# A hybrid decoder layer with 64 experts: a fifth gate and up slot, a loop body of 20 experts, VectorE's whole down rests, five channel pieces first

## The edit

Gate and up weights get five slots in place of four. The fifth lies in the memory of the shared expert's sum, and is first loaded when that sum has been stored; down keeps four. The loop has two turns of 20 experts, with four experts written out ahead of it and 20 behind it. VectorE makes the whole rest of down; GpSimd makes none. TensorE computes five channel pieces ahead of the first memory logits (three before), and the order of the bank fills and of ScalarE's emptying follows. Eight roundings (the upper four rows of blocks of the output weights and of the mix) go from ScalarE to GpSimd.

```diff
...
 SLOTS = 4
+GU_SLOTS = 5
 AHEAD = 4
-UNROLL = 8
+UNROLL = 20
+TURNS = 2
 SKEW = 640
...
     + [("qT", 2), ("qT", 3)] + [("ql", h) for h in range(H)]
-    + [("qm", 0), ("qm", 1), ("gc", 0), ("ml", 0, 0), ("ml", 0, 1), ("hc", 0), ("ml", 1, 0), ("ml", 1, 1), ("gb", 0)]
-    + [("ml", 2, 0), ("ml", 2, 1), ("gc", 1), ("ml", 3, 0), ("ml", 3, 1), ("hc", 1)]
-    + [("pmT", b, m) for b in (0, 1) for m in range(MB)] + [("gb", 1)]
+    + [("qm", 0), ("qm", 1), ("gc", 0), ("hc", 0), ("gb", 0), ("ml", 0, 0), ("ml", 0, 1), ("gc", 1)]
+    + [("ml", 1, 0), ("ml", 1, 1), ("ml", 2, 0), ("ml", 2, 1), ("hc", 1), ("ml", 3, 0), ("ml", 3, 1), ("gb", 1)]
+    + [("pmT", b, m) for b in (0, 1) for m in range(MB)]
     + [("pmT", b, m) for b in (2, 3) for m in range(MB)] + [("yc", j) for j in range(2)]
...
     w_lo = [at(f"w_lo{s}", 24 * s, 24 * KB // 4, dt=F32R) for s in range(SLOTS)]
+    fifth = at("fifth", 112, 4096)
+    fifth_lo = at("fifth_lo", 112, 4096, dt=F32R)
     sh_sg = at("sh_sg", 168, FE)
...
     mix_his, mix_los = sem("mix_his"), sem("mix_los")
+    wo_high_his, mix_high_his = sem("wo_high_his"), sem("mix_high_his")
     root1 = sem("root1")
-    gu_loaded = [sem(f"gu_loaded{s}") for s in range(SLOTS)]
+    gu_loaded = [sem(f"gu_loaded{s}") for s in range(GU_SLOTS)]
     d_loaded = [sem(f"d_loaded{s}") for s in range(SLOTS)]
...
     gu_his, gu_los = sem("gu_his"), sem("gu_los")
-    d_his, d_lo_v, d_lo_p = sem("d_his"), sem("d_lo_v"), sem("d_lo_p")
+    d_his, d_lo_v = sem("d_his"), sem("d_lo_v")
     hT_padded = sem("hT_padded")
...
     Wgu_lo, Wd_lo = zip(*[weights(w) for w in w_lo])
+    Wgu += (fifth[:, :].rearrange("p (g k f) -> p g k f", g=2, k=DK),)
+    Wgu_lo += (fifth_lo[:, :].rearrange("p (g k f) -> p g k f", g=2, k=DK),)
         return view[:, :, 4 * j:4 * j + 4, :]
+
+    def gu_slot(n):
+
+        return (2, 3, 0, 1, 4)[n % GU_SLOTS]
+
+    def gu_count(turn, n):
+
+        return turn * (UNROLL // GU_SLOTS * 32) + (n // GU_SLOTS + 1) * 32
...
+    turn = [0]
+
     def run_experts(eng, step):
+        turn[0] = 0
         for e in range(AHEAD):
             step(e, e, first=e == 0)
-        with eng.Fori(0, (E - 2 * AHEAD) // UNROLL) as i:
+        with eng.Fori(0, TURNS) as i:
+            turn[0] = i
             for n in range(AHEAD, AHEAD + UNROLL):
                 step(i * UNROLL + n, n)
-        for e in range(E - AHEAD, E):
-            step(e, e % UNROLL, last=e == E - 1)
+        turn[0] = TURNS
+        for e in range(AHEAD + TURNS * UNROLL, E):
+            step(e, e - TURNS * UNROLL, last=e == E - 1)
...
         def load_first(e):
-            s = (e + 2) % SLOTS
-            load_gu(e, s, gu_loaded[s])
-            load_d(e, s, d_loaded[s])
+            load_gu(e, gu_slot(e), gu_loaded[gu_slot(e)])
+            load_d(e, (e + 2) % SLOTS, d_loaded[(e + 2) % SLOTS])
...
-        with sp.Fori(1, E // SLOTS) as i:
-            for n in range(SLOTS):
-
-                s = (n + 2) % SLOTS
-                sp.wait_ge(gu_summed, i * SLOTS + (n + 1 - SLOTS))
-                load_gu(i * SLOTS + n, s, gu_loaded[s])
-                sp.wait_ge(down_summed, (i * SLOTS + (n + 1 - SLOTS)) * 2)
-                load_d(i * SLOTS + n, s, d_loaded[s])
-
+        sp.wait_ge(acc_stored, 16 * TB)
+        load_gu(4, gu_slot(4), gu_loaded[gu_slot(4)])
+
+        def load_next(e, n):
+
+            sp.wait_ge(gu_summed, e + 1)
+            load_gu(e + GU_SLOTS, gu_slot(n), gu_loaded[gu_slot(n)])
+            sp.wait_ge(down_summed, (e + 1) * 2)
+            load_d(e + SLOTS, (n + 2) % SLOTS, d_loaded[(n + 2) % SLOTS])
+
+        with sp.Fori(0, TURNS) as i:
+            for n in range(UNROLL):
+                load_next(i * UNROLL + n, n)
+        for e in range(TURNS * UNROLL, E - GU_SLOTS):
+            load_next(e, e)
+        e = E - GU_SLOTS
+        sp.wait_ge(down_summed, (e + 1) * 2)
+        load_d(e + SLOTS, (e + 2) % SLOTS, d_loaded[(e + 2) % SLOTS])
...
+        wait_dma(pool, "w_out_high")
+        for k in (4, 5, 6, 7):
+            pool.tensor_copy(w_out_hi[:, hi_place(k), :], w_out[:, k, :]).then_inc(wo_high_his, 1)
+        pool.wait_ge(s_filled, NO_S[("pT", *UNITS[5], UNITS[5][0])] + 1)
+        emptied_s(pool, ("yc", 1))
+        for k in (4, 5, 6, 7):
+            pool.tensor_copy(mixT_hi[:, hi_place(k), :], mixT[:, k, :]).then_inc(mix_high_his, 1)
+
         pool.wait_ge(s_filled, NO_S[("ol", *UNITS[-1])] + 1)
...
-        def lo_half(e, n):
-
-            pool.wait_ge(d_his, e + 1)
-            s = (n + 2) % SLOTS
-            pool.tensor_tensor(Wd_lo[s][:, 1, :], Wd[s][:, 1, :], d_hi(n)[:, 1, :], ALU.subtract).then_inc(d_lo_p, 1)
-
         def scatter_e(e, n, first=False):
...
         def expert(e, n, first=False, last=False):
-            ending = isinstance(e, int) and e >= E - 2
-            if not ending:
-                lo_half(e, n)
             if not first:
                 scatter_e(e - 1, n - 1, first=isinstance(e, int) and e - 1 < 2)
-            if ending and not last:
-                lo_half(e, n)
             if not (isinstance(e, int) and e >= E - AHEAD):
...
         empty(("gc", 0), gcT[:, 0, :])
+        act.wait_ge(bias_stored, 16)
+        empty(("hc", 0), u[:, 0, 2:])
+        empty(("gb", 0), gbT[:, 0, :])
         mem_exps(0)
         att_exps(0)
-        act.wait_ge(bias_stored, 16)
-        empty(("hc", 0), u[:, 0, 2:])
+        empty(("gc", 1), gcT[:, 1, :])
         mem_exps(1)
-        empty(("gb", 0), gbT[:, 0, :])
         mem_exps(2)
-        empty(("gc", 1), gcT[:, 1, :])
+        empty(("hc", 1), u[:, 1, 2:])
         mem_exps(3)
         att_exps(1)
-        empty(("hc", 1), u[:, 1, 2:])
-        memory_probs(0)
-        memory_probs(1)
         empty(("gb", 1), gbT[:, 1, :])
-        memory_probs(2)
-        memory_probs(3)
+        for b in range(TB):
+            memory_probs(b)
         for j in range(2):
...
                 att_exps(i + 1)
-            if 3 <= i <= 6:
-                wait_dma(act, "w_out_high")
-                out_weights_rounded(i + 1)
             if i == 0:
...
                 latent_out(*units[i - 1])
-        for k in (4, 5, 6, 7):
-            mix_rounded(k)
         latent_out(*units[-1])
...
-            act.activation(gu_hi(n, j), half(Wgu[(n + 2) % SLOTS], j), ACT.Copy).then_inc(gu_his, 1)
+            act.activation(gu_hi(n, j), half(Wgu[gu_slot(n)], j), ACT.Copy).then_inc(gu_his, 1)
...
-            s = (n + 2) % SLOTS
-            act.wait_ge(gu_loaded[s], (e - n % SLOTS) * 8 + 32)
+            act.wait_ge(gu_loaded[gu_slot(n)], gu_count(turn[0], n))
             if isinstance(e, int) and e < 3:
...
-            dve.wait_ge(mix_his, n + 1)
+            dve.wait_ge(*((mix_high_his, n + 1) if k >= 4 else (mix_his, n - 3)))
             dve.tensor_tensor(mixT_lo[:, k, :], mixT[:, k, :], mixT_hi[:, hi_place(k), :], ALU.subtract).then_inc(mix_los, 1)
-            dve.wait_ge(wo_his, n + 1)
+            dve.wait_ge(*((wo_high_his, n + 1) if k >= 4 else (wo_his, n - 3)))
             dve.tensor_tensor(w_out_lo[:, k, :], w_out[:, k, :], w_out_hi[:, hi_place(k), :], ALU.subtract).then_inc(wo_los, 1)
...
             dve.wait_ge(gu_his, e * 2 + (1 + j))
-            s = (n + 2) % SLOTS
+            s = gu_slot(n)
             dve.tensor_tensor(half(Wgu_lo[s], j), half(Wgu[s], j), gu_hi(n, j), ALU.subtract).then_inc(gu_los, 1)
...
                 s = (n + 2) % SLOTS
-                dve.tensor_tensor(Wd_lo[s][:, 0, :], Wd[s][:, 0, :], d_hi(n)[:, 0, :], ALU.subtract).then_inc(d_lo_v, 1)
+                dve.tensor_tensor(Wd_lo[s], Wd[s], d_hi(n), ALU.subtract).then_inc(d_lo_v, 1)
             dve.wait_ge(hT_hi_made, e + 1)
...
         pe.wait_ge(x_lo, TB)
-        channels(0)
-        channels(1)
-        channels(2)
+        for i in range(5):
+            channels(i)
         memory_logits(0)
         logits(0)
-        channels(3)
+        channels(5)
         memory_logits(1)
-        channels(4)
         memory_logits(2)
-        channels(5)
+        channels(6)
         memory_logits(3)
         logits(1)
-        channels(6)
+        channels(7)
         memory_turned(0)
         memory_turned(1)
-        channels(7)
         logits(2)
...
             pe.wait_ge(d_lo_v, e + 1)
-            if not last:
-                pe.wait_ge(d_lo_p, e + 1)
             pe.wait_ge(hT_lo_made, e + 1)
...
             pe.wait_ge(gu_los, e * 2 + (1 + j))
-            hi, lo = gu_hi(n, j), half(Wgu_lo[(n + 2) % SLOTS], j)
+            hi, lo = gu_hi(n, j), half(Wgu_lo[gu_slot(n)], j)
             for k in range(4):
```

## The program it belongs to

```python
proj = x @ w_in
c_q, c_kv, k_idx, idx_w, g_b, g_c, h_conv, q_mem = jnp.split(proj, np.cumsum(IN_SIZES)[:-1], axis=-1)
y_a = dsa_attention(c_q, c_kv, k_idx, idx_w, w_uq, w_uk, w_uv, w_qidx, rel_bias)
y_b = short_conv(g_b, g_c, h_conv, conv_w)
y_c = memory_attention(q_mem, mem, w_mem_k, w_mem_v)
mix = jnp.concatenate([y_a, y_b, y_c], axis=-1) @ w_out
x = layer_norm(ALPHA * x + mix, ln1_g, ln1_b)
# for every expert e, over the tokens that chose it (y is then added to their rows):
y = (jax.nn.silu(x[tok] @ w_gate[e]) * (x[tok] @ w_up[e])) @ w_down[e] * wt[:, None]
x = layer_norm(ALPHA * x + routed + shared, ln2_g, ln2_b)
```

## Baseline

| what | us |
|---|---|
| median of three runs | 998.1 |
| profiled execution, its own time | 998.27 |
| profiled execution, span of the trace | 996.5 |
| TensorE busy in the span | 930.9 |
| VectorE, ScalarE, GpSimd busy | 745.9, 664.8, 576.4 |
| first to last start of a rounding of gate and up | 300.0 to 950.2 |

### One profiled run, no edit

One profiled execution on the slowest core, in us unless ns is written; L12 is line 12 of the kernel. 1 busy time (PEld: TensorE's weight loads), 2 busy tenths in 40 slices (PEclk: granted clock), 3 DMA queues, 4 the chain that ended last, 5 costly groups with the idle time before them and its releaser, 6 DMA issues.

```text
span 996.5 us, 13851 instructions
## 1 busy us (share of the span) xinstructions
PE 930.9 (93%) x4354; PEld 681.9 (68%) x4354; DVE 745.9 (75%) x1257; ACT 664.8 (67%) x862; POOL 576.4 (58%) x245
## 2 busy tenths in 40 slices
PE   6999699899998999999999899999999989999991
PEld 2666476558655777777777677777777767777760
DVE  0559956667856887878878778787878778787868
ACT  2355155762214788888888778888888878888852
POOL 1317043000004688878877668888888758888740
PEclk9999799999999999999999999999999999999996
DMA  9431003241493699999999999999999999999954
GB/s 350 180 122 48 0 1 138 99 198 43 196 354 130 251 348 361 361 360 360 365 367 362 355 347 375 346 372 357 371 345 368 357 331 364 344 374 355 335 162 170
DMA packets 52417, 274.70 MB, mean 276 GB/s; under 512 B 10436, under 2 KB 11204, under 8 KB 26530
## 3 DMA queue, kind: packets, MB, share of 16 engines
q1 hardware_dynamic: 35280, 234.96, 61.6%
q0 software_dynamic: 15360, 37.50, 14.9%
q10 hardware_dynamic: 1744, 1.86, 0.6%
HBM read 257.77 MB, written 33.18 MB: 292 GB/s over the span
## 4 chain that ended last, share of the span: by engine, by line
PE 76%; DVE 9%; DMA 9%; issue 3%; ACT 2%; SPq 0%; ACTq 0%; DVEq 0%; POOLq 0%
PE bank L1512 68%; PE bank L1517 8%; DMA W<-in_w_e_up 6%; DVE sel L1122 2%; DVE top L1116 2%; DMA X<-in_x 1%; ACT w_hi L904 1%; DMA y_rows<-y,idx_u 1%; DVE w_lo L1378 1%; DMA rel<-in_rel_bias 1%; DVE oh L1320 1%; DVE sh_acc L1487 0%; DVE xgT_lo L1394 0%; DVE w_out_lo L1210 0%; DVE yr L1492 0%
## 5 line engine op out<-in xcount | busy, mean ns | idle before, releaser
L1378 DVE TENSOR_TENSOR w_lo<-W,w_hi 128x2048 fp32r<-128x2048 f32 x128 | 296.3, 2320 | 112.9 <-ACT w_hi L904 112.7
L904 ACT ACTIVATE w_hi<-W 128x2048 fp32r<-128x2048 f32 x128 | 244.7, 1915 | 56.4 <-PE bank L1512 48.0
L641 POOL TENSOR_TENSOR w_lo<-W,w_hi 128x1024 fp32r<-128x1024 f32 x63 | 214.6, 3406 | 106.2 <-ACT w_hi L964 106.2
L1512 PE MATMUL bank<-w_hi,xgT_hi 128*96 128x512 f32 x512 | 208.8, 408 | 2.9 <-issue 1.7
L1512 PE MATMUL bank<-w_hi,xgT_lo 128*96 128x512 f32 x512 | 204.9, 400 | 0.0
L1512 PE MATMUL bank<-w_lo,xgT_hi 128*96 128x512 f32 x512 | 203.6, 398 | 0.0
L625 POOL DMA_INDIRECT y_rows<-y,idx_u x63 | 188.7, 2995 | 18.8 <-ACT y L929 9.1
L619 POOL DMA_INDIRECT xg<-x_rows,idx_u x64 | 113.1, 1767 | 23.2 <-issue 19.0
L964 ACT ACTIVATE w_hi<-W 128x2048 fp32r<-128x2048 f32 x63 | 120.3, 1910 | 0.0
L1512 PEld LDWEIGHTS bank<-w_hi,xgT_hi 128*96 128x96 f32 x512 | 84.0, 164 | 37.0 <-issue 2.9
L1512 PEld LDWEIGHTS bank<-w_hi,xgT_lo 128*96 128x96 f32 x512 | 83.9, 164 | 36.9 <-issue 0.5
(11 more groups left out here) (237 smaller groups left out, 1382.0 us busy)
## 6 DMA issues: line engine op xcount, KB each, us to landing
W<-in_w_e_gate SPq DMA_DIRECT2D x64, 1024.0 KB, 10.9
W<-in_w_e_up SPq DMA_DIRECT2D x64, 1024.0 KB, 17.5
W<-in_w_e_down SPq DMA_DIRECT2D x64, 1024.0 KB, 11.9
w_chan<-in_w_chan SPq DMA_DIRECT2D x4, 1024.0 KB, 26.2
w_out_sb<-in_w_out SPq DMA_DIRECT2D x2, 2048.0 KB, 8.4
yr<-y_rows SPq DMA_DIRECT2D x8, 512.0 KB, 5.5
xT<-in_xT SPq DMA_DIRECT2D x4, 512.0 KB, 11.1
y_rows<-zeros POOLq DMA_DIRECT2D x4, 512.0 KB, 5.1
```

Source lines behind the costliest of these rows:

```text
L641: pool.tensor_tensor(Wd_lo[s][:, 1, :], Wd[s][:, 1, :], d_hi(n)[:, 1, :], ALU.subtract).then_inc(d_lo_p, 1)
L904: act.activation(gu_hi(n, j), half(Wgu[(n + 2) % SLOTS], j), ACT.Copy).then_inc(gu_his, 1)
L1378: dve.tensor_tensor(half(Wgu_lo[s], j), half(Wgu[s], j), gu_hi(n, j), ALU.subtract).then_inc(gu_los, 1)
L1512: return pe.matmul(dst, lhsT, rhs, start=start, stop=stop)
```

## On the chip

The kernel now needs 1.0% less time.

The changed kernel takes 987.98 us, the median of four runs (985.21 to 989.38), against 998.24 us of the kernel before on the same chip. The ratio is 0.9895 with a 95% interval of 0.9861 to 0.993: 10.3 us faster, inside the range of 967 to 990 us, at its slow end.

What follows compares the result with a forecast made beforehand. Two stretches were taken to set the end: TensorE standing for VectorE's top-k near 112 us, and the expert loop, TensorE full except for late weights, DMA engines full. Sum: 998 - 12 - 10 + 2 = 978 us, range 967 to 990.

Steps and rivals of the forecast that it cites:

- 12 us from the front: Ahead of the experts: 10 us from channel-piece work filling TensorE's stand near 112 us, plus 2 us for eight roundings leaving ScalarE.
- 10 us from the experts: In the loop of experts: 10 us kept of 15 us from removed waits, constant waits and fewer turns.
- 2 us lost to VectorE's longer rests: In the first experts, where VectorE is late: 2 us charged for its added 1.1 us per expert, which fits in the loop.
- a sixth fits before the blocked bank: Near 112 us: with five channel pieces ahead of the first memory logits, a sixth fits too; about 10 us gained.
- the hole: Near 112 us: TensorE, out of free banks, stands for VectorE's top-k, busy 0.29 of 10 us at clock 0.62.
- plus 2 us for the eight roundings that leave ScalarE: In the front: taking eight roundings off ScalarE was to gain 2 us.
- should remove those waits, about 10 us over the loop: Loop of experts: the fifth slot issues gate and up one expert earlier, removing TensorE's waits for late weights, about 10 us.
- sixteen more become constant, 4 us: Experts: sixteen more get constant waits, whose experts start 9.65 us apart against 9.9 us for a loop's first; 4 us gained.
- five turns fewer give 1 us: Loop of experts: five fewer turns of the loop were to gain 1 us.
- only 10 of these 15 us are kept: Loop of experts: DMA engines, at share 1.02 and 361 GB/s, were read as at their limit, so 10 of 15 us remain.

## Looking back

### Why the prediction was right in its range and wrong in its terms

The forecast was 978 us, as 12 us from the front (the part ahead of the experts), 10 us from the experts, and 2 us lost to VectorE's longer rests. The kernel took 988.0 us, 10.3 us less than before; direction and range held, and the gain was half of what was forecast.

The main cause of the measured gain is the fifth slot for gate and up weights: with four slots and the rest of the change kept, 8.8 us of the 10.3 us were lost. The loop's part of the change, with the front as before, brought 7.9 us. The front brought only 2.6 us of the 12: the five channel pieces were worth 9.2 us (measured with the roundings on ScalarE in both kernels), and moving eight roundings to GpSimd cost 6.6 us of that. So what the sum is short of lies in the front. The experts' forecast, 10 less 2, came out near 7.9 us by luck, as its terms show.

1. With five channel pieces ahead, "a sixth fits before the blocked bank, so about 10 us of piece work fills the hole". The mechanism was right: in the 10 us behind 112 us, where TensorE had stood for VectorE's top-k choice, it went from 0.3 to 10.0 busy us, and the granted clock from 0.62 to 1.00. The size was 6.8 us at the start of the output product. Behind the pieces TensorE waited 2.3 and 1.9 us for banks that ScalarE emptied after VectorE's masking, waits that it did not have before.

2. "plus 2 us for the eight roundings that leave ScalarE." This step failed, with the wrong sign. With the roundings back on ScalarE the kernel was 6.6 us faster by the ratio, 5.0 us by the medians. The relief of ScalarE was there: TensorE ended the attention 0.6 us earlier with the roundings on GpSimd. But the output product behind it then waited for VectorE's rests of output weights and mix, not for ScalarE, and these began when the load of the layer's input had landed, which is issued when VectorE has read the last logits. GpSimd's casts of the output weights (5.4 us for four) ran while VectorE masked logits, three maskings took 1.51 us in place of 0.69 us, and the load was issued 0.85 us later; that it also took 0.9 us longer to land has no cause shown. TensorE waited 4.2 us in place of 1.9 us, and its output product, at a granted clock of 0.93 instead of 1.00, took 24.5 us in place of 22.0. I had counted ScalarE's time as if it all lay in the chain, and GpSimd's as if it cost nobody anything. No run moves the four roundings of the weights and the four of the mix apart, and 1.8 us of the difference lie at the loop's jump, whose cost varied between kernels with the same loop. The Trainium skill (page "SBUF — State Buffer", section "Who interferes with whom") says that VectorE and GpSimd share a pair of ports which one of them holds for a whole instruction. The trace agrees in part: each slowed masking is longer by 0.83 us, less than one cast of 1.36 us, but the first masking, which began inside the first cast, was not slowed.

3. The fifth slot "should remove those waits, about 10 us over the loop"; of the experts, "sixteen more become constant, 4 us, and five turns fewer give 1 us". The first two held: the starts of the kernel before show 10.5 us of such waits, ScalarE's waits for loads fell from 6.9 to 2.9 us, and the written-out experts ran at 9.64 us against 9.98 us, 5.4 us over sixteen. The third failed: a turn of 8 experts cost 0.3 us at its jump, the one of 20 costs 8.9 us, 6.5 us of standing and 2.4 us of matmuls at a low clock (7.1 to 9.2 us in the other kernels with this loop). The kernel before with nothing changed but a body of 28 experts showed the same jump (6.0 us, then 8.5 us for 24 matmuls that take 5.7) with its four slots, so it comes with the long body, not with the slot. I had priced a long jump by short ones. The count of instruction packets goes with it: 5 through the loop before, 27 to 28 with the bodies of 28 and 20. The Trainium skill (page "Runtime: NRT & Kernel Launch", section "Instruction fetch mechanics") states a store of 2048 instructions for TensorE, and that a taken branch to a target outside the window held waits until it is fetched. An expert has 100 matmuls and weight loads, so a body of 8 would fit by that figure; one of 20 has 2000 of them, and with the 13 waits that the code writes for each expert about 2260 by estimate, and would not. The traces agree with both, but no run has a body between 8 and 20, and ScalarE and VectorE stood at the jump too (6.4 and 5.4 us), so which engine's code decides is not shown.

4. "But the DMA engines are full", and "I read that as their limit, so only 10 of these 15 us are kept". The limit is real. With one turn of 20 and 40 experts written out, nothing jumped back and experts ran at 9.64 us up to expert 22, until the lead of the fifth slot was used up, and then at 10.15 us, with the DMA engines at 368 GB/s: 5.6 us gained in place of the 22.5 that the jump and the pace would give. With half the down weights left out of that kernel's loads, the waits were gone and the time was 962.3 us. But in the changed kernel the limit is not what took the 5 us that I took off for it. That one ran its loop at 9.98 us and lost 8.9 us at the jump, and its loads kept up, with 2.9 us of waits. The jump took the place of the limit, and without it the limit would take most of the same.

5. "in the first experts, where it is late, I charge 2 us" for VectorE's whole down rest. No such cost is in the trace: expert 2 starts 10.9 us behind expert 1, against 11.2 us before, and TensorE waits for no down rest in the loop. This part of the change was not undone alone, so what it is worth stays a reading of the traces.

So the experts' terms missed one by one and met in the sum: a jump of 8.9 us that was priced at a gain of 1 us stood against 5 us taken off for a limit and 2 us charged for rests, neither of which was paid. That the total stayed inside the range, at its slow end, owes as much to this as to the terms.

### What to carry to other kernels

Price a loop's jump for the body it will have: here a body of 8 experts jumped for 0.3 us, while bodies of 20 and 28 stood for some microseconds and paid again in the clock behind it. A deeper buffer against a rate limit buys its own depth once, here about one expert, and not a pace; work out the pace from the bytes, and test it by leaving bytes out. When two costs stand in parallel, as the jump and the transfers here, the price of one read from a trace is not what its removal gives: 22.5 us were taken out and the kernel got 3 (by the traces) to 6 us (by the ratio) faster. Before work goes to an idle engine, look at what it slows while it runs, and at what is released by the work that gets slower, here a load that the next product waits for.

### What the runs showed of the hardware

- The jump back of a body of 20 or 28 experts cost 5.7 to 6.9 us of standing in five kernels, with 7.1 to 8.5 us for the 24 matmuls behind it; a body of 8 cost 0.3 us.
- The same matmuls, with the same data, ran 24 in 5.57 us and 9.64 us an expert in code without a loop's counter, and 5.67 and 9.98 us in the loop of two turns or more; a loop of one turn ran like written-out code.
- Waits of 3.0 to 6.9 us of TensorE were followed by a lower granted clock (0.93 from 200 to 250 us, 0.68 from 555 to 565 us in the changed kernel); ones of 1.8 to 2.0 us ahead of the output product were not.
- A VectorE operation on 128x512 floats that reads two tiles took 1.51 us in place of 0.69 us, three times, while GpSimd made casts of 128x1024 floats of 1.36 us each.
- With up to 33 us from the issue of a load to its landing, the 16 DMA engines moved 368 GB/s for 300 us and no more: 1.02 of their time. At 329 GB/s their share was still 0.98, so the share alone does not tell a full queue from one with room; the landing time (14 us at the longest, against 33) does.
